# Weight refill, token gather and overflow passes of a mixture-of-experts stage put in another order

## The chip, the cores and the metric

One core of one Trainium2 chip runs the whole layer in one launch. The metric is device time in microseconds (us), the median of several runs. The profiled execution is one more run, recorded by the hardware profiler; its rows are quoted with times from the start of its span.

## What is computed

An encoder layer over 768 tokens (a sequence of 512 and one of 256) of width 1024, in f32: a mixer (latent attention with 4 heads, and multi-scale pooling) with a residual, and then a mixture of 32 experts. Only the second half matters here:

```python
h = x + token_mixer(rms_norm(x, g_attn_norm), ...)          # ends with concat(attn, pool) @ w_out
a = rms_norm(h, g_ffn_norm)
# top-1 of 4 groups, then top-2 of the 8 experts of that group; two experts for each token
for e in range(32):
    hdn = silu(a @ w_gate[e]) * (a @ w_up[e])                # 1024 -> 256
    y = y + combine[:, e:e+1] * (hdn @ w_down[e])            # 256 -> 1024
out = h + y
```

## The kernel before

Each engine runs its own program, written out by hand; the order of an engine's work is the order in the file, and engines meet at semaphores (`wait_ge`, `then_inc`). PE multiplies, DVE and ACT copy and do the arithmetic, POOL issues the indirect DMAs, SP issues the weight loads.

**Output product and routing.** `for i in range(NT)` runs over 6 tiles of 128 tokens. For each tile PE makes the output product in two halves (`out_part`), transposes h, makes the router's logits of the tile before (L738), and then `slots(i - 2)` and `more_slots(i - 2)` (L755, L765): small one-hot products that add up, over all tiles, a table of which token sits in which slot of which expert. Their operands `slot_a` (made by DVE in `slot_of`) and `slot_b` (made by ACT in `slot_gates`) have one buffer each, so tile i's can only be made when the products of tile i - 1 are done. After the loop come the last logits, `slots(4)`, `more_slots(4)`, `ranks(5)`, `slots(5)`, the totals, `more_slots(5)`.

**From table to gather.** After the last `slots`, DVE runs `slot_of`, `table_place`, and then `slot_tables`: two column copies of token numbers (L1398), two of gate factors (L1402), and one constant (L1407). Each counts `idx_done` up by one. POOL waits for `idx_done` 5 and issues the gather of the first expert pair's token rows (L1562).

**Expert stage.** Experts are worked in 16 pairs (j and j + 16), 64 slots for each expert, so a pass fills 128 rows. For pair j, PE runs `gate_up` (L817, 64 matmuls: 32 for gate, then 32 for up), the transposes of the next pair's gathered rows (L804), `hidden_transposes` (L824), `down` (L833). ACT and DVE make silu, hidden and the copies; POOL adds the result rows to the output in DRAM by an accumulating indirect DMA (L1581) and gathers the rows of pair j + 2. If an expert of the pair has more than 64 tokens, an **overflow pass** follows: the same products once more on `more_rows` with the same weights, `again` in `passes_counter`, after the pair's own `down`. Whether there is one is read at run time from `counts_i`.

**Weights.** Each pair needs 6 transfers of 1 MB (gate, up, down, for two experts). There are three buffers. Pair 0 is loaded early; pairs 1 and 2 from the moment the last tile's h is done (`h_done` 12); pair j from 3 on goes into the buffer of pair j - 3 by `refill` on SP. `load_pair` lets at most three transfers be in flight: transfer n waits until transfer n - 3 has landed (L278). `refill` waits (L456) for `gu_mm` of pair j - 3 and of all its overflow passes before it loads gate and up, and for `y_mm` of both before it loads down:

```python
def used(kind):
    sp.wait_ge(kind(main), j - 2)
    sp.wait_ge(kind(over), passes)
    sp.sem_inc(refill_go, 1)
used(lambda q: q.gu_mm)
load_pair(sp, j, b, range(4))
used(lambda q: q.y_mm)
```

Of the kernel before, what the change touches and what calls it, by code (L numbers as in the profile page):

```python
# [16 lines left out]
P = 128  # L17
# [20 lines left out]
FH = 256  # L38
# [8 lines left out]
NO_TOKEN = 1024  # L47

# [46 lines left out]
def build(nc, a, out):  # L95
# [6 lines left out]
    with ctx:  # L102
# [3 lines left out]
        def region(size, *groups):  # L106

            got = []
            for group in groups:
# [12 lines left out]
         idx_all, idx_more, idx_now, idx_last, gate_all, more_all, gate, gate_rows, g_x) = region(  # L122
            4896,
# [6 lines left out]
             ("g_x", [P, KD], F32)])  # L130
# [22 lines left out]
             ("slot_a", [P, 4, P], F32), ("slot_b", [P, 2, 3, E], F32)],  # L153
# [80 lines left out]
        class PassSignals:  # L234


            def __init__(self, prefix, o):
# [3 lines left out]
                self.gu_mm, self.silu_done = sem(prefix + "gu_mm"), sem(prefix + "silu_done")  # L241
# [15 lines left out]

        units = [(s, hp, qt) for hp in range(2) for s in range(2) for qt in range(TILES[s])]
# [36 lines left out]
        def passes_counter(eng):  # L295


            before = eng.alloc_register("more_before")
            eng.reg_mov(before, 0)

            def run(j, again):
                todo = eng.value_load(counts_i[0:1, 3, bass.ds(j, 1)], min_val=0, max_val=PASSES - 1)
                with eng.If(todo > 0):
                    with eng.Fori(1, todo + 1) as p:
                        n = eng.snap(before)
                        again(n, p)
                        eng.reg_add(before, before, 1)
            return run
# [53 lines left out]
        def _(sp):  # L362
# [84 lines left out]
            def refill(j, b):  # L447
# [9 lines left out]

                used(lambda q: q.gu_mm)
                load_pair(sp, j, b, range(4))
# [13 lines left out]
        def _(pe):  # L473
# [276 lines left out]
            def slots(i):  # L750
# [3 lines left out]
                for c in range(2):  # L754
                    mm = pe.matmul(ps[:, 5, 0:3 * E], slot_a[:, c, :], slot_b[:, c, :, :].rearrange("t n e -> t (n e)"),  # L755
# [3 lines left out]
            def more_slots(i):  # L759

                pe.wait_ge(slot_a_done, 2 * (i + 1))
                if i == NT - 1:
                    pe.wait_ge(idx_done, 5)
                for c in range(2):
                    mm = pe.matmul(ps[:, 5, 128:128 + 3 * E], slot_a[:, 2 + c, :], slot_b[:, c, :, :].rearrange("t n e -> t (n e)"),  # L765
# [3 lines left out]
            for i in range(NT):  # L769
# [7 lines left out]
                if i >= 2:  # L777
                    slots(i - 2)
                    more_slots(i - 2)
# [8 lines left out]
            slots(NT - 2)  # L788
            more_slots(NT - 2)
# [4 lines left out]
            more_slots(NT - 1)  # L794
# [54 lines left out]
            more_passes = passes_counter(pe)  # L849

            def pair(j, i, b, last):

                gate_up(main, b, j)
                if not last:
# [11 lines left out]

                def again(n, p):
                    gather_transposes(over, more_rows[:, :], over.gathered[0], n + 1)
                    gate_up(over, b, n)
                    hidden_transposes(over, n)  # L870
                    pe.wait_ge(main.y_act, j + 1)
                    pe.wait_ge(main.y_dve, j + 1)
                    down(over, b, n)
                    pe.wait_ge(over.y_act, n + 1)
                    pe.wait_ge(over.y_dve, n + 1)

                more_passes(j, again)
# [6 lines left out]
        def _(act):  # L884
# [149 lines left out]
            def slot_gates(i):  # L1034
                act.wait_ge(mask_done, i + 1)
                if i >= 1:
                    act.wait_ge(slot_mm, i)
                    act.wait_ge(more_mm, i)
                for n, scale in ((0, consts[:, C_TOK + i:C_TOK + i + 1]), (2, route_f[:, 404 + i:405 + i])):
                    for c in range(2):  # L1040
                        ins = act.activation(slot_b[:, c, n, :], route_f[:, 224 + E * c:224 + E * (c + 1)], ACT.Copy, scale=scale)
                ins.then_inc(slot_b_done, 1)
                act.wait_ge(wts_done, i + 1)
                for c in range(2):
                    ins = act.activation(slot_b[:, c, 1, :], route_f[:, 224 + E * c:224 + E * (c + 1)], ACT.Copy,
# [18 lines left out]
            store_gates(last)  # L1064

# [10 lines left out]
            def silu(q, n, g):  # L1076
                act.wait_ge(q.gu_mm, n + 1)
                act.wait_ge(q.gate_done, n + 1)
                act.activation(s_act[:, q.o, :], ps[:, 2, 0:FH], ACT.Silu, scale=gate[:, g, 1:2]).then_inc(q.silu_done, 1)  # L1079
# [6 lines left out]
            more_passes = passes_counter(act)  # L1086

            def pair(j, i, b, last):
                silu(main, j, b)
                if not last:  # L1090
                    x_copy(main, j + 1)
                y_copy(main, j, b)

                def again(n, p):
                    x_copy(over, n)
                    silu(over, n, 3)
                    y_copy(over, n, 3)

                more_passes(j, again)
# [6 lines left out]
        def _(dve):  # L1106
# [236 lines left out]
            def slot_of(i):  # L1343
# [11 lines left out]
                if i >= 1:  # L1355
                    dve.wait_ge(slot_mm, i)
                    dve.wait_ge(more_mm, i)
                for n in range(2):
                    for c in range(2):
                        ins = dve.tensor_scalar(slot_a[:, 2 * n + c, :], slot_rank, float(LANE * n), RF[:, 394 + c:395 + c],  # L1360
# [29 lines left out]
            table_place(NT - 1)  # L1390


            dve.wait_ge(slot_mm, NT)

            def slot_tables(at, idx, factors):
                for lane in range(2):
                    r = slice(lane * LANE, (lane + 1) * LANE)
                    dve.tensor_scalar(idx[r, 0:PAIRS], ps[r, 5, at + PAIRS * lane:at + PAIRS * (lane + 1)], no_token[r], None,  # L1398
                                      ALU.add).then_inc(idx_done, 1)
                for lane in range(2):  # L1400
# [5 lines left out]
            slot_tables(0, idx_all, gate_all)  # L1406
# [17 lines left out]
            slot_tables(128, idx_more, more_all)  # L1424
# [17 lines left out]
            def hidden(q, n, g):  # L1442
# [5 lines left out]
                                         in1=ps[:, 2, FH:2 * FH].rearrange("t (p k) -> t p k", k=2),  # L1448
# [11 lines left out]
            more_passes = passes_counter(dve)  # L1460

            def pair(j, i, b, last):
                hidden(main, j, b)
                if not last:
# [5 lines left out]

                def again(n, p):
                    x_copy(over, n)
# [230 lines left out]
```

## Time and profile before

| | us |
|---|---|
| Median of 3 runs | 625.81 |
| The three runs | 623.0, 625.81, 626.37 |
| The profiled execution | 624.22 |
| Its span | 622.6 |
| PE busy in the span | 532.7 |
| DMA: read and written | 131.15 MB and 16.46 MB |

The span runs from the first to the last instruction; 1.6 us lie around it. An engine that is busy is not for that reason the limit: the stages have different limits, and the busy share is an average over them. The lists of waits say who stood still for whom. A table by windows says, for each stretch, how long every engine was busy, the clock that TensorE was granted (PEclk, 1.00 is 2.4 GHz, 0.50 is 1.2 GHz), the mean busy share of the 16 DMA engines, and the GB/s that they moved.

### The profile page before, as it was taken

The numbers are of one execution on the slowest core, as the hardware profiler recorded it, in microseconds if no ns is written. First come the engines' busy times: TensorE is split into PE (matmuls) and PEld (weight loads), VectorE is DVE, ScalarE is ACT, GpSimd is POOL, SyncE is SP. The second block draws the span as 40 slices with busy tenths as digits, with TensorE's granted clock in tenths as the row PEclk, the third lists the DMA queues.
The fourth block names the chain that finished last, engine by engine and source line by source line (L and its number), as shares of the span: only waits on it lengthen the run. The fifth ranks groups of instructions, "written<-read, shape, count | busy, mean of one in ns | idle before, by whom it ended". The sixth has DMA issues, their size and how long they took to land.

```text
span 622.6 us, 9156 instructions
## 1 busy us (share of the span) xinstructions
PE 532.7 (86%) x3140; PEld 378.7 (61%) x3141; DVE 220.4 (35%) x650; ACT 168.9 (27%) x412; POOL 130.6 (21%) x200
## 2 busy tenths in 40 slices
PE   5899999998798989899972888999977997878674
PEld 4788988885344567788852545666545564644341
DVE  4744235224959561555574111112101211110011
ACT  6743343322455421222330211111110211110010
POOL 0132132032333100021114011222211212111111
PEclk9999999999989999999985899999989999898998
DMA  8741100000621019433349969999999999999995
GB/s 337 266 104 35 35 1 1 1 0 1 212 87 47 1 46 390 187 123 106 103 172 356 344 212 411 386 386 375 366 364 416 392 386 384 368 376 380 386 375 123
DMA packets 33437, 140.69 MB, mean 226 GB/s; under 512 B 10488, under 2 KB 11147, under 8 KB 21350
## 3 DMA queue, kind: packets, MB, share of 16 engines
q1 hardware_dynamic: 25776, 124.33, 51.6%
q0 software_dynamic: 5856, 12.60, 8.2%
q10 hardware_dynamic: 1766, 3.25, 1.7%
q8 instruction: 22, 0.36, 0.3%
q14 instruction: 17, 0.14, 0.1%
HBM read 131.15 MB, written 16.46 MB: 237 GB/s over the span
## 4 chain that ended last, share of the span: by engine, by line
PE 44%; DMA 42%; DVE 7%; issue 2%; ACT 2%; SPq 1%; POOL 1%; POOLq 0%
DMA expert_w<-in_w_gate 19%; DMA expert_w<-in_w_up 17%; PE ps L488 8%; PE ps L489 7%; PE ps L493 7%; PE ps L817 4%; PE ps L653 3%; PE ps L594 3%; DMA w_uq_raw<-in_w_uq 2%; DVE p_sb L1245 2%; PE ps L608 2%; DMA x_res<-in_x_prompt 2%; DMA g_rows<-token_rows,idx_all 1%; PE ps L738 1%; PE ps L611 1%
## 5 line engine op out<-in xcount | busy, mean ns | idle before, releaser
L817 PE MATMUL ps<-expert_w,xT 128*64 128x256 f32 x1152 | 135.4, 392 | 19.8 <-DMA expert_w<-in_w_gate 10.3
L817 PEld LDWEIGHTS ps<-expert_w,xT 128*64 128x64 f32 x1152 | 98.9, 142 | 60.4 <-issue 31.9
L833 PE MATMUL ps<-expert_w,hT 128*64 128x512 f32 x272 | 65.5, 624 | 15.3 <-DMA expert_w<-in_w_down 9.3
L1446 DVE SCALAR_TENSOR_TENSOR hid<-s_act,gate,ps 128x256 f32<-128x256 f32 x18 | 12.0, 665 | 148.8 <-ACT s_act L1079 148.8
L1581 POOL DMA_INDIRECT out<-y_sb,idx_now x17 | 27.2, 1601 | 173.1 <-issue 141.6
L833 PEld LDWEIGHTS ps<-expert_w,hT 128*64 128x64 f32 x272 | 22.5, 142 | 47.4 <-issue 45.0
L1079 ACT ACTIVATE s_act<-ps,gate 128x256 f32<-128x256 f32 x18 | 8.5, 474 | 138.7 <-PE ps L817 138.7
L488 PE MATMUL ps<-w_in_hi,aT_hi 128*128 128x384 f32 (+2 forms) x120 | 43.7, 369 | 0.0
L489 PE MATMUL ps<-w_in_lo,aT_hi 128*128 128x384 f32 (+2 forms) x120 | 40.8, 345 | 0.0
L1458 DVE COPY y_sb<-ps 128x512 f32<-128x512 f32 x18 | 12.5, 692 | 79.1 <-PE ps L833 75.1
L1084 ACT ACTIVATE y_sb<-ps 128x512 f32<-128x512 f32 x18 | 10.7, 597 | 80.5 <-PE ps L833 76.6
L1073 ACT ACTIVATE xT<-ps,g_x 128x128 f32<-128x128 f32 x72 | 20.6, 368 | 27.4 <-PE ps L804 27.4
L804 PE MATMUL ps<-consts_sb,g_rows 128*128 128x128 f32 x128 | 19.4, 297 | 8.7 <-DMA g_rows<-token_rows,idx_all 8.7
L1533 POOL TENSOR_TENSOR w_out_lo<-w_out_raw,w_out_hi 128x1024 fp32r<-128x1024 f32 x8 | 19.0, 2377 | 34.1 <-ACT w_out_hi L986 34.1
L804 PEld LDWEIGHTS ps<-consts_sb,g_rows 128*128 128x128 f32 x128 | 16.1, 196 | 14.7 <-DMA g_rows<-token_rows,idx_all 8.9
L493 PE MATMUL ps<-w_in_hi,aT_lo 128*128 128x384 f32 (+2 forms) x120 | 24.3, 344 | 0.0
L489 PEld LDWEIGHTS ps<-w_in_lo,aT_hi 128*128 128x128 f32 x120 | 22.6, 188 | 2.7 <-issue 1.2
L488 PEld LDWEIGHTS ps<-w_in_hi,aT_hi 128*128 128x128 f32 x120 | 22.6, 188 | 2.7 <-issue 1.2
L1549 POOL TENSOR_SCALAR route_f<-route_f 128x1 f32<-128x1 f32 x6 | 2.4, 392 | 100.8 <-ACT h_junk L1013 100.8
L1282 DVE TENSOR_TENSOR h_sb<-ps,x_res 128x512 f32<-128x512 f32 x12 | 8.3, 691 | 40.0 <-PE ps L493 19.5
L594 PE MATMUL ps<-w_ukv_sb,cT_kv 128*128 128x512 f32 x48 | 21.6, 592 | 0.0
L493 PEld LDWEIGHTS ps<-w_in_hi,aT_lo 128*128 128x128 f32 x120 | 20.6, 188 | 1.6
(229 smaller groups left out, 923.0 us busy)
## 6 DMA issues: line engine op xcount, KB each, us to landing
expert_w<-in_w_gate SPq DMA_DIRECT2D x32, 1024.0 KB, 9.3
expert_w<-in_w_up SPq DMA_DIRECT2D x32, 1024.0 KB, 9.0
expert_w<-in_w_down SPq DMA_DIRECT2D x30, 1024.0 KB, 9.8
w_in_raw<-in_w_in SPq DMA_DIRECT2D x8, 608.0 KB, 9.9
w_out_raw<-in_w_out SPq DMA_DIRECT2D x8, 512.0 KB, 3.6
out<-h_sb SPq DMA_DIRECT2D x6, 512.0 KB, 4.5
token_rows<-h_sb ACTq DMA_DIRECT2D x6, 512.0 KB, 4.9
x_sb<-in_x_prompt SPq DMA_DIRECT2D x4, 512.0 KB, 11.7
```

The lines of the kernel that those rows point to most:

```text
L488: pe.matmul(dst, l_hi(k), r_hi(k), start=(first and k == ks[0]), stop=False)
L489: pe.matmul(dst, l_hi(k), r_lo(k), start=False, stop=False)
L493: mm = pe.matmul(dst, l_lo(k), r_hi(k), start=False, stop=(last and k == ks[-1]))
L594: mm = pe.matmul(ps[:, 5 + n, :], cT_kv[:, k, :], w_ukv[:, k, n * 512:(n + 1) * 512], start=(k == 0), stop=(k == KKV - 1))
L653: mm = pe.matmul(ps[:, 6 + u, 0:SEQS[s]], v_sb[:, FIRST[s] + c, h * DV:(h + 1) * DV], pT[:, u, c, 0:SEQS[s]], start=(c == 0), stop=(c == T ...
L804: mm = pe.transpose(ps[:, banks + k // 4, (k % 4) * P:(k % 4 + 1) * P], blocks[:, k, :], ident)
L817: mm = pe.matmul(ps[r, 2, g * FH:(g + 1) * FH], xT[:, q.o, k, r], w_gu(b, lane, k, g), start=(k == 0), stop=(k == KD - 1))
L833: mm = pe.matmul(ps[r, 4 + half, :], hT[:, q.o, k, r], w_dn(b, lane, k, half), start=(k == 0), stop=(k == 1))
L1073: ins = act.activation(xT[:, q.o, k, :], ps[:, bank, k * P:(k + 1) * P], ACT.Copy, scale=g_x[:, k:k + 1])
L1458: dve.tensor_copy(y_sb[:, buf, 512:1024], ps[:, 5, :]).then_inc(q.y_dve, 1)
L1533: pool.tensor_tensor(w_out_lo[:, k, :], w_out_raw[k % 3][:, :], w_out_hi[:, k, :].bitcast(F32), ALU.subtract).then_inc(w_out_lo_done, 1)
L1581: pool.indirect_dma_start(out=out, out_offset=bass.IndirectOffsetOnAxis(ap=idx, axis=0), in_=y_sb[:, buf, :], in_offset=None, compute_op=A ...
```

## The change

Six edits, in the order of the file.

1. **Refill in three steps.** The first half of `gate_up` signals `g_mm` of its own. `refill` loads the gate weights after `g_mm`, up after `gu_mm`, down after `y_mm`.
2. **Slot operands get five buffers** (`SLOT_BUFS`), and the slot products leave the tile loop: only tile 0's stay, in the last trip. `slots(1)` to `slots(4)` come after the last logits, `more_slots(1)` to `more_slots(5)` after the totals.
3. **Token columns first.** `slot_tables` is cut in two: `slot_tokens` comes directly after the last slot product, then `table_place`, then `slot_factors`. POOL waits for `idx_done` 2 instead of 5.
4. **Overflow products moved up.** The first overflow pass is cut in two. `opening` (transposes and `gate_up` of the overflow rows on PE, the copies and silu on ACT, the copies and hidden on DVE) comes directly after the pair's own `gate_up`; `closing` (`hidden_transposes`, `down`, copies of the result) after the pair's own `down`. Each half has a run-time condition of its own.
5. **A bank of its own** for the gate and up results of the overflow pass (6 in place of 2).
6. **A small Silu** on ACT after the last routing step, ahead of the expert stage.

```diff
+SLOT_BUFS = NT - 1
...
-            def run(j, again):
+            def first(j, opening):
                 todo = eng.value_load(counts_i[0:1, 3, bass.ds(j, 1)], min_val=0, max_val=PASSES - 1)
                 with eng.If(todo > 0):
-                    with eng.Fori(1, todo + 1) as p:
-                        n = eng.snap(before)
-                        again(n, p)
-                        eng.reg_add(before, before, 1)
-            return run
+                    opening(eng.snap(before))
+                return todo
+
+            def rest(todo, closing, again):
+                with eng.If(todo > 0):
+                    closing(eng.snap(before))
+                    eng.reg_add(before, before, 1)
+                    with eng.If(todo > 1):
+                        with eng.Fori(1, todo) as p:
+                            again(eng.snap(before))
+                            eng.reg_add(before, before, 1)
+            return first, rest
...
+                used(lambda q: q.g_mm)
+                load_pair(sp, j, b, range(2))
                 used(lambda q: q.gu_mm)
-                load_pair(sp, j, b, range(4))
+                load_pair(sp, j, b, range(2, 4))
                 used(lambda q: q.y_mm)
...
-                if i >= 2:
-                    slots(i - 2)
-                    more_slots(i - 2)
+                if i == NT - 1:
+                    slots(0)
+                    more_slots(0)
...
-            slots(NT - 2)
-            more_slots(NT - 2)
+            for i in range(1, NT - 1):
+                slots(i)
             ranks(NT - 1)
             slots(NT - 1)
             pe.wait_ge(pos_done, NT)
             pe.matmul(ps[:, 6, 128:128 + E], ones_bf, m_sum[:, 0, :], start=True, stop=True).then_inc(total_mm, 1)
-            more_slots(NT - 1)
+            for i in range(1, NT):
+                more_slots(i)
...
-                            mm = pe.matmul(ps[r, 2, g * FH:(g + 1) * FH], xT[:, q.o, k, r], w_gu(b, lane, k, g),
+                            mm = pe.matmul(ps[r, GU_BANK[q.o], g * FH:(g + 1) * FH], xT[:, q.o, k, r], w_gu(b, lane, k, g),
                                            start=(k == 0), stop=(k == KD - 1))
-                mm.then_inc(q.gu_mm, 1)
+                    mm.then_inc((q.g_mm, q.gu_mm)[g], 1)
...
+                def opening(n):
+                    gather_transposes(over, more_rows[:, :], over.gathered[0], n + 1)
+                    gate_up(over, b, n)
+
+                def closing(n):
+                    hidden_transposes(over, n)
+                    pe.wait_ge(main.y_act, j + 1)
+                    pe.wait_ge(main.y_dve, j + 1)
+                    down(over, b, n)
+                    pe.wait_ge(over.y_act, n + 1)
+                    pe.wait_ge(over.y_dve, n + 1)
...
+                todo = first_pass(j, opening)
                 if not last:
                     nb = (b + 1) % 3
                     gather_transposes(main, g_rows[:, nb, :], main.gathered[nb], i + 1 if b < 2 else i + 2)
...
-                more_passes(j, again)
+                rest_passes(todo, closing, again)
...
+            act.activation(warm[:, :], no_token, ACT.Silu)
...
-            table_place(NT - 1)
-
-
             dve.wait_ge(slot_mm, NT)
...
-            slot_tables(0, idx_all, gate_all)
+            slot_tokens(0, idx_all)
+            table_place(NT - 1)
+            slot_factors(0, gate_all)
...
-            pool.wait_ge(idx_done, 5)
+            pool.wait_ge(idx_done, 2)
```

ACT and DVE get the same `first_pass` and `rest_passes` around their own halves: on DVE `opening` is `x_copy(over)` and `hidden(over)`, on ACT `x_copy(over)` and `silu(over)`.

## Rows read from the trace of the kernel before

**Rows 1.** Waits of SP's DMA queue: who, total us, times, longest.

```profile
SPq L278 <- DMA expert_w<-in_w_gate: 85.0, 31, 5.1
...
SPq L456 <- PE ps L817: 13.4, 2, 11.7
```

**Rows 2.** Windows: stretch, length, PE, PEld, DVE, ACT, POOL, PEclk, DMA share, GB/s.

```profile
360.00:371.00 11.00, 7.89 (x68) 4.94 (x70) 1.77 (x3) 1.62 (x5) 1.62 (x1) 1.00 0.52 122
362.00:366.00 4.00, 4.00 (x40) 2.66 (x38) 0.00 (x0) 0.00 (x0) 0.25 (x1) 1.00 0.80 136
400.00:440.00 40.00, 37.65 (x279) 24.33 (x276) 6.94 (x15) 6.64 (x18) 9.21 (x12) 1.00 1.02 384
```

**Rows 3.** Timeline of SP: start, length of the issue, line, transfer.

```profile
368.72 0.90 SPq L278 DMA_DIRECT2D expert_w<-in_w_gate  x2
...
400.98 4.04 SPq L278 DMA_DIRECT2D expert_w<-in_w_gate  x2
...
588.67 4.67 SPq L278 DMA_DIRECT2D expert_w<-in_w_gate  x2
```

**Rows 4.** Chain of work that ended last: start, us, what; tile 3's slot products.

```profile
310.99 0.50 PE ps L755 x4
311.48 0.45 PE ps L765 x4
```

**Rows 5.** Timeline from the last residual to the gathers: start, us, engine, line.

```profile
317.92 0.69 DVE L1282 TENSOR_TENSOR h_sb<-ps,x_res 128x512 f32<-128x512 f32 x1 [2.56 <-PE ps L493]
...
325.40 0.21 PE L747 MATMUL ps<-m_sum,bf_consts 128*128 128x32 bf16 x1 [2.65 <-DVE m_sum L1320]
...
327.42 1.17 PE L755 MATMUL ps<-slot_b,slot_a 128*128 128x96 f32 x4 [1.77 <-DVE slot_a L1360]
...
329.02 0.49 DVE L1398 TENSOR_SCALAR idx_all<-ps,consts_sb 64x16 int32<-64x16 f32 x2
...
329.98 0.15 DVE L1407 CAST idx_all<-consts_sb 128x1 int32<-128x1 f32 x1
...
331.14 1.07 POOL L1562 DMA_INDIRECT g_rows<-token_rows,idx_all  x1 [8.06 <-DVE idx_all L1407]
...
335.36 1.02 POOL L1562 DMA_INDIRECT more_rows<-token_rows,idx_now  x1 [0.96 <-POOL idx_now L1610]
```

**Rows 6.** Timeline: pair 0, its overflow pass, and pair 1.

```profile
343.24 1.28 ACT L1079 ACT_TABLE_LOAD   x1
...
352.86 1.16 PE L804 MATMUL ps<-consts_sb,g_rows 128*128 128x128 f32 x8
...
355.25 3.65 PE L833 MATMUL ps<-expert_w,hT 128*64 128x512 f32 x16 [0.61 <-DVE hT L1453]
...
360.63 1.62 POOL L1581 DMA_INDIRECT out<-y_sb,idx_now  x1 [8.78 <-DVE y_sb L1458]
...
361.23 7.13 PE L817 MATMUL ps<-expert_w,xT 128*64 128x256 f32 x64 [1.23 <-ACT xT L1073]
...
370.67 3.65 PE L833 MATMUL ps<-expert_w,hT 128*64 128x512 f32 x16 [0.61 <-DVE hT L1453]
...
375.77 7.13 PE L817 MATMUL ps<-expert_w,xT 128*64 128x256 f32 x64 [1.45 <-DMA expert_w<-in_w_gate]
```

**Rows 7.** PE's products of later pairs; pair 6's overflow rows; landing times of that gather.

```profile
401.54 7.11 PE L817 MATMUL ps<-expert_w,xT 128*64 128x256 f32 x64
...
414.42 7.11 PE L817 MATMUL ps<-expert_w,xT 128*64 128x256 f32 x64
...
455.23 1.16 PE L804 MATMUL ps<-consts_sb,more_rows 128*128 128x128 f32 x8 [1.99 <-DMA more_rows<-token_rows,idx_now]
...
DMA to landing us min/median/max: 10.1/10.6/11.0
```

**Rows 8.** DMA queues in the stretch from 475 to 530 us: packets, MB, share.

```profile
q1 hardware_dynamic: 2628, 19.15, 84.5%
q0 software_dynamic: 1152, 2.42, 17.3%
```

More of the change, by code:

```diff
@@ L121, in build @@
         (consts, bf_consts, gains, tok_ids, neg_half, idx_pos, counts_i, m_sum, w_router, g_router,
-         idx_all, idx_more, idx_now, idx_last, gate_all, more_all, gate, gate_rows, g_x) = region(
-            4896,
+         idx_all, idx_more, idx_now, idx_last, gate_all, more_all, gate, gate_rows, g_x, warm) = region(
+            4928,
             [("consts_sb", [P, C_W], F32), ("bf_consts", [P, 2, P], BF16), ("gains", [P, N_VEC], F32),
@@ L847, in down_halves, with again @@
                     mm.then_inc(main.y_mm, 1)
-            more_passes = passes_counter(pe)
+            first_pass, rest_passes = passes_counter(pe)
             def pair(j, i, b, last):
                 gate_up(main, b, j)
+                def opening(n):
[8 more added lines that the diff above has]
+                    pe.wait_ge(over.y_dve, n + 1)
+                def again(n):
+                    opening(n)
+                    closing(n)
+                todo = first_pass(j, opening)
                 if not last:
@@ L1044, in slot_gates @@
                 for c in range(2):
-                    ins = act.activation(slot_b[:, c, 1, :], route_f[:, 224 + E * c:224 + E * (c + 1)], ACT.Copy,
+                    ins = act.activation(slot_b[:, i % SLOT_BUFS, c, 1, :], route_f[:, 224 + E * c:224 + E * (c + 1)], ACT.Copy,
                                          scale=route_f[:, 410 + c:411 + c])
@@ L1078, in silu @@
                 act.wait_ge(q.gate_done, n + 1)
-                act.activation(s_act[:, q.o, :], ps[:, 2, 0:FH], ACT.Silu, scale=gate[:, g, 1:2]).then_inc(q.silu_done, 1)
+                act.activation(s_act[:, q.o, :], ps[:, GU_BANK[q.o], 0:FH], ACT.Silu, scale=gate[:, g, 1:2]).then_inc(q.silu_done, 1)
             def y_copy(q, n, buf):
@@ L1084, in y_copy, with opening, closing, again @@
                 act.activation(y_sb[:, buf, 0:512], ps[:, 4, :], ACT.Copy).then_inc(q.y_act, 1)
-            more_passes = passes_counter(act)
+            first_pass, rest_passes = passes_counter(act)
             def pair(j, i, b, last):
                 silu(main, j, b)
+                def opening(n):
+                    x_copy(over, n)
+                    silu(over, n, 3)
+                def closing(n):
+                    y_copy(over, n, 3)
+                def again(n):
+                    opening(n)
+                    closing(n)
+                todo = first_pass(j, opening)
                 if not last:
@@ L1092, in pair @@
                 y_copy(main, j, b)
[L1094 to L1099, printed above, removed]
+                rest_passes(todo, closing, again)
             x_copy(main, 0)
@@ L1423, in _ @@
             dve.wait_ge(more_mm, NT)
-            slot_tables(128, idx_more, more_all)
+            slot_tokens(128, idx_more)
+            slot_factors(128, more_all)
             for lane in range(2):
@@ L1458, in y_copy, with opening, closing, again @@
                 dve.tensor_copy(y_sb[:, buf, 512:1024], ps[:, 5, :]).then_inc(q.y_dve, 1)
-            more_passes = passes_counter(dve)
+            first_pass, rest_passes = passes_counter(dve)
             def pair(j, i, b, last):
                 hidden(main, j, b)
+                def opening(n):
+                    x_copy(over, n)
+                    hidden(over, n, 3)
+                def closing(n):
+                    hT_copy(over, n)
+                    y_copy(over, n, 3)
+                def again(n):
+                    opening(n)
+                    closing(n)
+                todo = first_pass(j, opening)
                 if not last:
@@ L1469, in pair @@
                 y_copy(main, j, b, last)
-                def again(n, p):
-                    x_copy(over, n)
-                    hidden(over, n, 3)
-                    hT_copy(over, n)
-                    y_copy(over, n, 3)
-                more_passes(j, again)
+                rest_passes(todo, closing, again)
             gates(0, 0)
```

44 lines of the change are left out of this document (19 added, 25 removed).

## The prediction

> **What bounds the kernel now.** I read the list of SP's waits first, since SP issues every weight load. Nearly all its waits are at L278, for a transfer of its own to land: the stream of weights waits for itself [rows 1]. Only twice does SP stand at L456 for PE, 13.4 us together, 11.7 of them at once [rows 1]. The timeline of SP says where: pair 3's gate goes out at 368.72 [rows 3], directly behind the `gate_up` of pair 0's overflow pass, which ends at 361.23 + 7.13 = 368.36 [rows 6].
>
> Then I asked what the DMA engines did in that time. From 360 to 371 us their busy share is 0.52, so 11 x 0.48 = 5.3 us of them lie idle; what they do from 362 to 366, with 0.80 busy but only 136 GB/s, is the addition of pair 0's result to the output, issued at 360.63 [rows 2, 6]. So the stream itself stands for about 9 us, from some 361.5 to 370.5, and the addition uses part of the hole. Afterwards the share is 1.02 [rows 2]: there is no more to gain there by order alone. From 400.98 to 588.67 ten pairs are issued, 18.77 us for each [rows 3], while PE needs 414.42 - 401.54 = 12.88 us for one [rows 7]. From pair 3 on the stream sets the end; PE only matters where it holds a buffer back. Ahead of it stands the tile loop, where the chain of waits runs through PE alone, and both slot products are links of it [rows 4]. The loads of pairs 1 and 2 begin when the loop's last residual is done, at 317.92 + 0.69 = 318.6 [rows 5], so whatever shortens the loop moves the whole stream.
>
> **The change part by part.** Times are those of the execution before until I take the loop's gain off.
>
> *Slot products out of the loop.* On the chain the two take 0.50 + 0.45 = 0.95 us in a tile [rows 4]. Tiles 2, 3 and 4 lose them; tile 5 keeps as many as it had (tile 0's in place of tile 3's). Gain 3 x 0.95 = **2.85 us**. DVE has room for it: it waited 2.56 us for PE before the last residual [rows 5]. What was taken out comes back behind the loop: four products ahead of `ranks(5)` where there were two. At 1.17 us for one [rows 5], two more take 2.3 us, and PE stood 2.65 us there for DVE [rows 5]. So nothing is lost, or 2 us of the gather if the cover failed; the stream would not notice (below). Bounds for the loop: 1.9 (one tile meets another wait) to 2.85.
>
> *Token columns first.* The columns were made at 329.02, because `table_place` ran first, though the last slot product ended at 327.42 + 1.17 = 328.59 [rows 5]. Now they can end at 328.65 + 0.49 = 329.1, and POOL waits for them, not for the constant that ended at 330.13 [rows 5]: the gather starts 1.0 us earlier, at about 330.1 in place of 331.14 [rows 5]. That moves pair 0's products on PE, not the stream. `more_slots` pays: five in place of one at the end, 4 x 1.17 = 4.7 us [rows 5], and behind them stand DVE's overflow columns and then the gather of the overflow rows: 335.36 + 4.7 - 1.0 = 339.1, landing by 11.0 at 350.1 [rows 5, 7]. POOL's slot-table scatters queued behind it move as far, and so does the gather of pair 2's rows, which is wanted only after pair 1's `gate_up`. PE wants the overflow rows when pair 0's `gate_up` ends, at 352.86 - 1.0 = 351.9 [rows 6]. So the cover is under 2 us; if it fails, PE stands by the difference.
>
> *Overflow moved up, gate refilled on its own signal.* From 351.9: transposes 1.16, copies 1.23 as before [rows 6], so the overflow `gate_up` starts at 354.3; half of 7.13 later, at 357.9, its gate half is done, and at 361.4 all of it. SP can issue pair 3's gate at about 358.2 instead of 368.7. The transfers of pair 2 run until about 361.5, so the 9 us hole closes. The margin is 3 us, and it is also what would absorb a late overflow gather.
>
> What is late next is pair 3's down, which still waits for the result products of pair 0 and of its overflow pass. Pair 0's own needs, after 361.4, what it needed before, 355.25 + 3.65 - 352.86 = 6.0 us [rows 6]: 367.4. `closing` needs transposes and a copy behind DVE's copy of the result, at most the 370.67 - 368.36 = 2.3 us of before, which included silu and hidden [rows 6]; I take 1.5. Then 3.65: done at 372.6. Gate and up are 4.2 MB, at 384 GB/s [rows 2] 10.9 us, so they run dry at 372.4, and the first bytes of down come some 1.8 us after SP is released (368.72 to about 370.5, rows 3 and 2): 374.4. The stream stands 2 us. But the addition of pair 0's result, which followed its product by 360.63 - 358.90 = 1.7 us [rows 6], is issued at 369.1 and falls into this gap. I take 0.8 us of new idle time; ends 0.3 and 3.
>
> So of the 5.3 us of idle engines, 4.5 are won. Lower end 5.3 - 3 = 2.3; upper end the whole hole, 9 us, if the addition costs nothing when it runs beside the loads. I stay near the lower measure since the addition alone kept the engines 0.80 busy for 4 us [rows 2], time that has to be found somewhere. The Trainium skill says the same in "DMA: Bandwidth & Descriptors", section "Issuing engines are not separate DMA queues": transfers from SP and from GpSimd run on the same 16 engines and interleave. By that rule the addition is only displaced and the gain is 4.5; without it, 9.
>
> *The rest.* Pair 4's gate needs pair 1's, which PE starts about 1 us after 372.6; half of 7.13 later is 377.2, before the stream wants it (374.4 + 5.5 for 2 MB of down). Pair 6's overflow pass now makes PE wait for its gather before pair 6's own hidden; before it waited 1.99 us after it [rows 7]. PE loses some 6 us there, covered by two buffers of lead, at 18.77 - 12.88 = 5.9 us for each pair. The Silu on ACT moves a table load of 1.28 us that ran at 343.24 under pair 0's `gate_up` [rows 6]: nothing. The bank of its own: nothing, it allows the new order. The second condition for each pair on PE, ACT and DVE: the nearest row is the end of an overflow pass with its loop, from 370.67 + 3.65 = 374.3 to 375.77 [rows 6], 1.45 us including the copy of the result; so 0 to 1 us, hidden under 5.9 us of slack but not behind the last pair, where I take 0 since the transposes of hidden run meanwhile.
>
> **Sum.** 2.85 + 4.5 = 7.35 us. The profiled execution took 624.22 (a span of 622.6 and 1.6 around it), so its like would take 616.9. The three runs have a mean of 625.06, and their median 625.81 lies above both; I put the sum against the mean: **617.7 us**.
>
> **The rivals.** *The whole hole is won* (the addition fits beside the loads): 2.85 + 9 = 11.9, 613.2. For it: 384 GB/s at share 1.02 does not say that the engines are at their peak in bytes. Against it: share 0.80 for the addition alone. *Only the loop's gain arrives*: the overflow rows land late, or the down of pair 3 releases so late that the hole only moves from gate to down. This needs `closing` to end 5 us later than worked out: 2.85, 622.2, which counts as no change. For it: four engines hand over one after the other in `closing`. *Slower*: the second condition stalls. PE, ACT and DVE each take a jump over some hundred instructions between gate/up and hidden, in each of 16 pairs. It decides when it costs more than the 5.9 us that a pair has to spare; at 7 us it costs 12 x 1.1 = 13 us, and 7 behind the last pair, less 7.35: 638. Against it: the old condition jumped over the same pass in 14 of 16 pairs, and PE's products follow each other at 12.88 us with all jumps in it [rows 7]; from 475 to 530 us no queue but the weights' and POOL's moved a packet [rows 8], so nothing was fetched for a jump. The Trainium skill warns of just this, in "Runtime: NRT & Kernel Launch", section "Instruction fetch mechanics": a taken branch to a place outside the pages held makes the engine fetch before it goes on. The trace of before shows none in the loop, for a smaller loop.
>
> **How the numbers follow.** Forecast 0.68, the whole hole 0.14, only the loop 0.13, slower 0.05. The forecast's own ends are 617.7 + 1 + 2.2 = 620.9 (loop 1.9, new idle 3) and about 615. I give 612.5 to 622.5, which takes in both neighbours and leaves out the slower case and little more. About 0.5% (3.1 us) is what a measurement of this kernel can tell from no change: faster by more 0.82, within it 0.13, slower 0.05.
>
> **What would show it.** In the profile after: the slot products gone from the chain of the loop and its end near 315.8; SP's 11.7 us wait at L456 gone, with a wait of 1 to 5 us for the result product (L833) in its place; the DMA share near 1 where the hole was; 18 to 19 us for each pair as before. A loop no shorter, or a hole in front of pair 3's gate, would prove me wrong; a gain over 10 us would say that the addition is free beside the loads.

## The result, and the profile after

| | kernel before | changed kernel |
|---|---|---|
| median of 8 runs | 624.68 us | 621.28 us |
| ratio, 95% interval | 1 | 0.9931 [0.9909, 0.9953], so 4.3 us less (2.9 to 5.7) |
| profiled execution (span) | 624.22 (622.6) | 617.01 (615.4) |

The ratio, with its interval, is estimated from the runs of both kernels and is not the quotient of the two medians, which lie 3.4 us apart. The change is faster, and 621.28 lies in the range given, but 3.6 us above the forecast of 617.7 and above 620.9, the upper end that the prediction gave to the forecast itself. The profiled execution, at 617.01, seems to hit the 616.9 worked out for it. It is the lowest of the eight (617.01 to 623.25), so its trace shows the changed kernel at its best, and part of what follows is why the others take longer.

**The loop and the columns.** The timeline of the changed kernel around the loop's end (start, us, engine, line, operation, in brackets the idle time before it and what ended that):

```profile
314.22 0.69 DVE L1310 TENSOR_TENSOR h_sb<-ps,x_res 128x512 f32<-128x512 f32 x1 [2.90 <-PE ps L505]
...
326.42 1.07 POOL L1599 DMA_INDIRECT g_rows<-token_rows,idx_all  x1 [7.05 <-DVE idx_all L1423]
...
327.65 4.22 PE L777 MATMUL ps<-slot_b,slot_a 128*128 128x96 f32 x20 [0.51 <-DVE idx_all L1436]
...
335.13 1.02 POOL L1599 DMA_INDIRECT more_rows<-token_rows,idx_now  x1 [0.96 <-POOL idx_now L1647]
```

The last residual stands at 314.22 where it stood at 317.92 [rows 5]: 3.70 us earlier. Not all of that is the loop. The second product of the logits gives a tile's period, first before the change, then after:

```profile
265.11 1.87 PE L738 MATMUL ps<-w_router,a2T 128*128 128x36 f32 x16
...
309.12 1.87 PE L738 MATMUL ps<-w_router,a2T 128*128 128x36 f32 x16
```

```profile
263.93 1.87 PE L750 MATMUL ps<-w_router,a2T 128*128 128x36 f32 x16
...
305.39 1.87 PE L750 MATMUL ps<-w_router,a2T 128*128 128x36 f32 x16
```

Three tiles lie between the two lines of each: 14.67 us for one before, 13.82 after, 0.85 less. That makes 2.55; the other 1.15 of the 3.70 lie ahead of these tiles, where the change moved nothing. From the last residual to the gather of pair 0's rows it is 12.20 us now and was 13.22 [rows 5]: the columns are worth 1.0, as worked out. The five `more_slots` take 4.22 us, and the overflow gather goes out at 335.13, about when it did before: I had worked out 339.1 less the loop's gain, which with the 3.70 of this execution is 335.4.

**The hole.** Windows of the changed kernel (columns as in [rows 2], DMA share and GB/s last), then the timeline of its weight loads on SP, of PE, and of POOL's addition:

```profile
360.00:371.00 11.00, 8.56 (x50) 3.78 (x48) 1.71 (x3) 1.20 (x2) 1.62 (x1) 1.00 1.02 360
400.00:440.00 40.00, 35.97 (x270) 23.62 (x268) 7.07 (x16) 6.34 (x18) 9.20 (x12) 1.00 1.02 380
```

```profile
353.73 3.93 SPq L281 DMA_DIRECT2D expert_w<-in_w_gate  x2
...
367.76 0.85 SPq L281 DMA_DIRECT2D expert_w<-in_w_down  x2
373.14 2.36 SPq L281 DMA_DIRECT2D expert_w<-in_w_gate  x2
```

```profile
338.54 8.63 PE L830 MATMUL ps<-expert_w,xT 128*64 128x256 f32 x64 [1.24 <-ACT xT L1094]
347.10 1.17 PE L817 MATMUL ps<-consts_sb,more_rows 128*128 128x128 f32 x8
349.68 7.13 PE L830 MATMUL ps<-expert_w,xT 128*64 128x256 f32 x64 [1.41 <-DVE xT L1465]
...
363.95 3.65 PE L846 MATMUL ps<-expert_w,hT 128*64 128x512 f32 x16 [0.83 <-DVE hT L1483]
369.21 7.13 PE L830 MATMUL ps<-expert_w,xT 128*64 128x256 f32 x64 [1.60 <-DVE y_sb L1488]
```

```profile
364.48 1.62 POOL L1618 DMA_INDIRECT out<-y_sb,idx_now  x1 [15.10 <-DVE y_sb L1488]
```

Pair 3's gate goes out at 353.73, in the middle of the overflow `gate_up` (349.68), where it went out at 368.72 [rows 3]. The share in the hole is 1.02 where it was 0.52 [rows 2]. Pair 3's down follows `closing`'s product at 367.6, and the addition runs at 364.48 beside the loads; in that stretch 360 GB/s are moved, 20 less than from 400 to 440 us at the same share. The rule of the Trainium skill that the prediction drew on ("DMA: Bandwidth & Descriptors", section "Issuing engines are not separate DMA queues") says that both use the same 16 engines and interleave; the share of 1.02 with both at work agrees.

**The end.** SP's 11.7 us wait [rows 1] is gone; what it waits for PE now is spread over the whole stage (total, times, longest):

```profile
SPq L466 <- PE ps L846: 11.1, 5, 5.2
SPq L466 <- PE ps L830: 7.1, 5, 3.5
```

Next I compared what PE waits for from pair 4's `gate_up` to pair 15's, first before the change (414 to 606 us), then after (412 to 601):

```profile
PE ps L817 <- DMA expert_w<-in_w_gate: 8.8, 5, 3.2
PE ps L833 <- DMA expert_w<-in_w_down: 8.7, 6, 2.1
PE ps L817 <- DMA expert_w<-in_w_up: 5.9, 5, 1.5
PE ps L833 <- DVE hT L1453: 3.6, 6, 0.6
PE ps L804 <- DMA more_rows<-token_rows,idx_now: 2.0, 1, 2.0
```

```profile
PE ps L846 <- DVE hT L1483: 9.2, 8, 1.3
PE ps L817 <- DMA more_rows<-token_rows,idx_now: 7.7, 1, 7.7
PE ps L846 <- DMA expert_w<-in_w_down: 4.1, 4, 1.1
PE ps L817 <- DMA g_rows<-token_rows,idx_now: 4.0, 1, 4.0
```

Before, PE waited 8.8 + 8.7 + 5.9 = 23.4 us for weights: that was its whole reserve against the stream. After, 4.1 us are left. DVE's copies took 5.6 of it, pair 6's overflow rows 5.7, a late gather behind them 4.0. The rest is shown by the stretch from the start of pair 4's `gate_up` to the start of pair 15's (columns as in [rows 2]), before and after:

```profile
414.42:600.92 186.50, 154.40 (x1082) 97.17 (x1079) 28.60 (x60) 27.17 (x73) 36.81 (x48) 0.96 1.01 383
```

```profile
412.58:593.59 181.01, 151.48 (x1082) 96.60 (x1080) 29.54 (x59) 26.68 (x72) 36.80 (x48) 0.94 1.01 385
```

The same 1082 products keep PE busy 2.9 us less, so over the whole stretch the products cost no more than before. But PE goes through it 5.5 us sooner: that part of the reserve went into an earlier end. The chain of work that ended last shows the same: before, it came to the last pair through the transfer of its up weights; now it goes through PE and DVE pair by pair.

### The profile page after: what moved, and what is told of

Same layout as the page of the kernel before. It is cut to its first block, busy times and chain, and to the rows that moved or that the text cites. A ratio compares the mean times of both kernels' runs of the same rounds, so it can differ in the third digit from the quotient of the medians.

```text
span 615.4 us, 9210 instructions
## 1 busy us (share of the span) xinstructions
PE 532.2 (86%) x3140; PEld 381.6 (62%) x3141; DVE 219.0 (36%) x650; ACT 169.5 (28%) x413; POOL 130.6 (21%) x200
## 4 chain that ended last, share of the span: by engine, by line
PE 49%; DMA 36%; DVE 6%; SPq 3%; issue 2%; ACT 1%; POOL 1%; DVEq 1%; POOLq 0%
DMA expert_w<-in_w_down 17%; DMA expert_w<-in_w_up 15%; PE ps L500 8%; PE ps L501 7%; PE ps L505 7%; PE ps L830 7%; PE ps L846 5%; PE ps L665 3%; DMA q_x<-in_g_k_head 3%; PE ps L606 2%; PE ps L620 2%; DMA x_res<-in_x_prompt 2%; SPq L404 1%; PE ps L750 1%; PE ps L652 1%
## 5 line engine op out<-in xcount | busy, mean ns | idle before, releaser
L830 PE MATMUL ps<-expert_w,xT 128*64 128x256 f32 x1152 | 131.3, 386 | 8.6 <-DVE y_sb L1488 3.4
L1310 DVE TENSOR_TENSOR h_sb<-ps,x_res 128x512 f32<-128x512 f32 x12 | 8.3, 691 | 38.4 <-PE ps L505 17.3
L620 PE MATMUL ps<-kT,qT 128*128 128x512 f32 (+1 forms) x48 | 20.9, 561 | 0.8 <-DVE rT L1249 0.8
```

The source lines that it names most:

```text
L620: pe.matmul(ps[:, bank + u, 0:n], qT[:, h, q], kT[:, h, keys], start=True, stop=False)
L830: mm = pe.matmul(ps[r, GU_BANK[q.o], g * FH:(g + 1) * FH], xT[:, q.o, k, r], w_gu(b, lane, k, g), start=(k == 0), stop=(k == KD - 1))
```

## What the theories were

The expectations below name three. *A*: the stream sets the end, and the added conditions and pair 6's early overflow pass are hidden, as predicted. *B*: PE's chain has become longer, by some 0.5 us per pair and several at pair 6, and now sets the end itself. *C*: PE stops for its own instructions in some executions, where the loop over the pairs has grown. Ratios are against the kernel before, timed on the same chip in the same batch.

## Experiments

**The changed kernel again**, no edit.

> The changed kernel once more, beside the others on one chip, and a second trace of it. Theory A (the stream of weights sets the end; the second condition for each pair and the wait for pair 6's overflow rows are hidden): about 4 us under the kernel before in time, and a trace in which PE waits for weights in the last pairs. Theory B (PE's own chain has grown, by 0.5 us in each pair and by some 6 us at pair 6, and PE reaches the end last): the same time, but PE's products follow each other without a wait for weights from about pair 9 to the end, and SP waits for PE at L466 now and then.

Measured: 622.45 us, 0.9925 [0.9891, 0.9959]; profiled at 622.48. This execution differs in one thing (timeline of PE, a window, and SP's loads):

```profile
370.40 2.81 PE L830 MATMUL ps<-expert_w,xT 128*64 128x256 f32 x24 [1.73 <-DVE y_sb L1488]
376.08 6.22 PE L830 MATMUL ps<-expert_w,xT 128*64 128x256 f32 x40 [2.87 <-issue]
...
391.68 3.67 PE L830 MATMUL ps<-expert_w,xT 128*64 128x256 f32 x32 [2.75 <-issue]
```

```profile
376.00:380.00 4.00, 3.92 (x24) 2.37 (x26) 0.00 (x0) 0.00 (x0) 0.00 (x0) 0.64 0.47 132
```

```profile
368.81 0.86 SPq L281 DMA_DIRECT2D expert_w<-in_w_down  x2
377.43 0.86 SPq L281 DMA_DIRECT2D expert_w<-in_w_gate  x2
```

PE stops 2.87 us after 24 of pair 1's 64 gate/up products, with no wait that the profile shows ("issue"), and again in pair 2. Pair 4's gate hangs on pair 1's gate products: it goes out at 377.43 instead of 373.14, and the DMA share falls to 0.47 there. The hole that was closed in front of pair 3's gate opens again in front of pair 4's. At the end PE waits for weights, 0.86 us for pair 15's up and 0.39 for its down, so the stream is last by a little, as A has it; from pair 9 to 14 PE waits for weights only once, 1.16 us, as B has it. This execution doesn't decide between the two.

**The loop alone**: the kernel before with the slot products taken out of the loop, nothing else.

```diff
+SLOT_BUFS = NT - 1
...
-                if i >= 2:
-                    slots(i - 2)
-                    more_slots(i - 2)
+                if i == NT - 1:
+                    slots(0)
+                    more_slots(0)
```

> The kernel before with the slot products' move alone (five buffers, the products behind the loop). Both theories: three tiles shorter by 0.85 us each, so 2.5 us under the kernel before, about 0.996 of it; the hole in front of pair 3's gate stays at about 9 us of stream. If less arrives, the loop's gain is lost behind the loop.

Measured: 622.28 us, 0.9941 [0.9913, 0.9968], 3.7 us less (2 to 5.4). The term of 2.85 arrives, and the hole stays: from 357 to 368 us, the stretch of the hole moved up with the loop's end, the DMA share is 0.54.

**The overflow pass whole again**: the changed kernel, but the first pass runs uncut behind its pair's own `down`, under one condition.

```diff
-                todo = first_pass(j, opening)
...
-                rest_passes(todo, closing, again)
+                whole_pass(j, again)
```

> The changed kernel with every overflow pass whole again behind its pair's own down product, and one condition for each pair, as in the kernel before; the rest of the change stays. Theory A: the hole in front of pair 3's gate comes back but for half of the overflow gate_up (3.6 us), so 3 to 4 us slower than the changed kernel, about 0.998 of the kernel before. Theory B: the hole costs the same, but PE is back at 12.9 us for a pair and at 2 us of wait at pair 6, which wins most of it back: within 1.5 us of the changed kernel, about 0.993 to 0.995.

Measured: 618.6 us, 0.9883 [0.9844, 0.9922]. Both expectations missed (0.998, and 0.993 to 0.995): without the early overflow products the kernel isn't slower; if anything it is faster. Pair 3's gate goes out at 360.59, on `g_mm` of the overflow pass: 44.7 us behind the first gate load of the stage, where it was 49.7 before and 38.4 after the change. The window of that stretch, and the same stretch moved up by the 3.1 us by which the first gate load came earlier:

```profile
360.00:371.00 11.00, 9.12 (x54) 4.12 (x48) 1.08 (x2) 0.47 (x1) 0.00 (x0) 0.84 0.95 351
356.90:367.90 11.00, 9.12 (x72) 5.24 (x70) 1.08 (x2) 0.47 (x1) 0.47 (x1) 0.93 0.91 286
```

The share is 0.95, or 0.91, where it was 0.52 [rows 2]: the gate's own signal closes most of the hole without the move. And PE keeps its reserve: in 411 to 603 us it waits 7.3 + 7.0 + 3.8 = 18.1 us for weights, 1.8 for pair 6's overflow rows.

**The same kernel on another occasion.**

> The changed kernel with the overflow pass whole behind its pair's own down product, the same kernel as in an earlier run (0.988 of the kernel before), on another occasion. If that order is really better than the changed kernel's (0.9925 and 0.9931), it stands again at 0.986 to 0.991; if the earlier difference was scatter between occasions, at 0.992 to 0.995.

Measured: 619.44 us, 0.9914 [0.9884, 0.9943], between the two expectations. The two runs of this kernel (0.9883, 0.9914) lie below the two of the changed kernel (0.9931, 0.9925), but the intervals overlap. So no run shows a gain by the move; that it costs some 2 us is likely and not shown.

**Cut only for pair 0**: pair 6 and all later pairs keep the whole pass.

```diff
-                todo = first_pass(j, opening)
+                split = isinstance(j, int) and j == 0
+                if split:
+                    todo = first_pass(j, opening)
...
```

> The changed kernel with the overflow pass cut in two for pair 0 alone; all other pairs keep theirs whole behind their own down product, with one condition. Theory A: as the changed kernel, within 1 us. Theory B: PE needs 12.9 us for a pair instead of 13.4 and waits 2 us instead of 7.7 at pair 6, so the end is the stream's again: 2 to 4 us faster than the changed kernel, about 0.987 of the kernel before.

Measured: 620.56 us, 0.991 [0.9876, 0.9943], between the two expectations. The period of later pairs is back at 12.87 us, but this execution has a stop, after the same 24 products of pair 1 (40 of the 64 follow it), and the share from 377 to 380 us falls to 0.37:

```profile
376.99 4.54 PE L837 MATMUL ps<-expert_w,xT 128*64 128x256 f32 x40 [2.61 <-issue]
```

**Less code**: the changed kernel, and the one cut for pair 0 only (there for pair 0 alone), without the loop for third and further passes. The first leaves out all such passes, the second those of pair 0.

```diff
-                    with eng.If(todo > 1):
-                        with eng.Fori(1, todo) as p:
-                            again(eng.snap(before))
-                            eng.reg_add(before, before, 1)
```

> The changed kernel without the loop for a third and later pass of a pair (which these inputs do not need; that part of the computation is left out). The order stays: opening, own down, closing, in every pair. Theory C (PE stands still where it jumps over code that must be fetched again: 28 instruction packets in place of 22, and stops of 2.6 to 2.9 us inside pair 1's and pair 2's gate_up with no releaser): 22 or 23 packets, no such stops, pair 4's gate 2 to 4 us earlier, 2 to 3 us faster than the changed kernel. Theory B (the second condition and pair 6's wait): the packets do not matter, PE's 13.4 us for a pair and 8 us of wait at pair 6 stay, and so does the time, within 1 us of the changed kernel.

> As the kernel with the pass cut in two for pair 0 alone, but without pair 0's loop for a third and later pass (left out of the computation; these inputs do not need it). Theory C: the stop of 2.6 us inside pair 1's gate_up goes, pair 4's gate goes out some 3 us earlier, 2 to 3 us faster than that kernel, and about 1 us faster than the kernel with no pass cut at all: about 0.987 of the kernel before. Theory B: as that kernel, 0.991.

Measured: 618.65 us, 0.99 [0.987, 0.993], and 617.97 us, 0.9891 [0.9851, 0.9931]. The instruction queue moves 22 packets in both instead of 28 and 23, and no stop shows in the one execution profiled of each. Against the longer kernels (0.9931 and 0.9925; 0.991) that is 1.2 to 1.9 us less, with overlapping intervals. In the first, PE is the limit as in the changed kernel: its period is 13.41, it waits 7.9 us for pair 6's overflow rows, and 1.1 + 0.3 for weights from pair 4 on. So B is seen at work in it; for C the trace speaks, and the times don't contradict it.

**The refill in two steps**: the kernel with the whole pass, where the gate waits for `gu_mm` again.

```diff
-                used(lambda q: q.g_mm)
-                load_pair(sp, j, b, range(2))
                 used(lambda q: q.gu_mm)
-                load_pair(sp, j, b, range(2, 4))
+                load_pair(sp, j, b, range(4))
```

> The kernel with no overflow pass cut, and with the refill back at two steps (gate waits for the end of gate_up again). If the gate's own signal is what that kernel wins beside the loop: pair 3's gate goes out 3.6 us later, the hole grows by 3.6 us, and the time by 2.5 to 3.6 us: about 0.993 of the kernel before. If the stream's hole is not what counts: no difference.

Measured: 622.79 us, 0.9956 [0.9932, 0.998]. The hole is back:

```profile
360.00:371.00 11.00, 9.12 (x52) 4.12 (x48) 1.08 (x2) 0.47 (x1) 0.00 (x0) 0.84 0.62 220
```

The share is 0.62 where the same kernel with the signal had 0.95. Against 0.9883 and 0.9914, 0.9956 is 2.6 to 4.6 us; the first interval lies apart from it, the second overlaps it at the edge. The traces agree: from the first gate load to the last down load it is 281.65 us here, 278.82 and 278.13 in the two runs with the signal. That is the price of the gate's own signal; the 4.5 us of the prediction lie at its upper end.

**Columns late**: the kernel with the whole pass, but `table_place` ahead of the token columns and POOL waiting for `idx_done` 5.

```diff
+            table_place(NT - 1)
             dve.wait_ge(slot_mm, NT)
...
             slot_tokens(0, idx_all)
-            table_place(NT - 1)
...
-            pool.wait_ge(idx_done, 2)
+            pool.wait_ge(idx_done, 5)
```

> The kernel with no overflow pass cut, and with the table's token columns after table_place again and the gather behind idx_done 5. There PE's pair 0 decides when pair 3's gate goes out, so the 1.0 us of the earlier gather should count in full: 1 us slower than that kernel, about 0.990 of the kernel before. If PE's pair 0 does not decide: no difference.

Measured: 620.58 us, 0.9932 [0.9909, 0.9955]. It lies 1.1 to 3 us above the runs with early columns, with overlapping intervals. Where pair 0's products decide when pair 3's gate is released, the 1.0 us is passed on to the stream; that it is, the times suggest and the traces don't: pair 3's gate goes out 46.6 us behind the first gate load instead of 44.7, but the last down load 278.95 us behind it, against 278.82 and 278.13.

**The count read early**: the changed kernel, but each engine reads a pair's count of overflow passes ahead of its `gate_up`, `silu` or `hidden`.

```diff
+                todo = more_count(j)
                 hidden(main, j, b)
...
-                todo = first_pass(j, opening)
+                first_pass(todo, opening)
```

> The changed kernel with one thing moved: the read of a pair's count of overflow passes stands ahead of that pair's gate/up products (TensorE), Silu (ScalarE) and hidden product (VectorE), and not behind them; both conditions stay. If TensorE's 0.53 us more per pair is the wait for that read between VectorE's hidden product and its next step, the per-pair period goes from 13.41 us back towards 12.9, the wait of gate on 'issue' (4.7 us, 13 times) goes, and the time falls by up to 3 us, to about 0.988 of the kernel before. If the cost is the jump over the body itself, the period stays at 13.4 and the time within 1 us of the changed kernel's 621 to 622.5. Stops of TensorE inside pair 1's or 2's gate/up products may occur as before in either case.

Measured: 620.87 us, 0.9934 [0.9908, 0.996]. The cause of the longer period is found, but the time that was to come with it (0.988) didn't. First the chain that ended last, of the changed kernel, inside one pair (start, us, what):

```profile
587.84 0.07 DVE hid L1476
...
587.94 0.31 DVEq L305
...
588.29 0.19 DVEq L305
...
588.57 0.06 DVEq L306
...
590.14 3.65 PE ps L846 x16
```

L305 reads the count, L306 is the condition: 0.31 + 0.19 + 0.06 = 0.56 us between DVE's hidden product and its next step. Then PE's down products late in the changed kernel, and in the one that reads early:

```profile
563.32 3.65 PE L846 MATMUL ps<-expert_w,hT 128*64 128x512 f32 x16 [1.15 <-DVE hT L1483]
```

```profile
526.93 3.65 PE L847 MATMUL ps<-expert_w,hT 128*64 128x512 f32 x16 [0.61 <-DVE hT L1486]
```

The wait falls from 1.15 to 0.61, and the period from 13.41 us to 12.87. But pair 6 comes earlier to rows that don't, and PE stops four times, 8.5 us in all:

```profile
457.09 1.97 PE L818 MATMUL ps<-consts_sb,more_rows 128*128 128x128 f32 x8 [9.05 <-DMA more_rows<-token_rows,idx_now]
...
483.58 7.13 PE L831 MATMUL ps<-expert_w,xT 128*64 128x256 f32 x64 [2.54 <-issue]
```

**The count read early, the pass whole.** The same edit on the kernel with the whole pass.

> The changed kernel with the overflow pass whole behind its pair's own down product (one condition per pair), and with the read of the count ahead of the pair's products as in the run beside it. Its period is 12.9 us already, so both theories of that period expect 618 to 619 us, the time of the same kernel without the early read, within 1 us. If the read behind the down product held TensorE too, the period falls below 12.8 us and the time to about 617.

Measured: 620.17 us, 0.9923 [0.9893, 0.9953], a little above the 618 to 619 us expected; its period was 12.87 already. This execution has two stops, 2.10 and 2.37 us, though the instruction queue moves 22 packets, as many as before the change, and none of them near the stops (369 to 374.5 us, 469 to 480 us).

## Why the prediction came out so

*The loop: right.* 2.85 us was worked out, the trace shows 2.55 and the loop alone 3.7 (2 to 5.4).

*The hole: right, for another reason.* 4.5 us were to be won and 2.6 to 4.6 were. But I put the gain on two edits together, the gate's own signal and the overflow pass moved up. The signal alone brings most of it. With the whole pass, the overflow `gate_up` stands where it stood, its gate half is done half of 7.13 us, 3.6, ahead of the whole, and the columns give 1.0: some 4.6 of the 5.0 us by which the gate load came earlier against the stream, and enough for a share of 0.95. I never worked out the signal without the move. The stage from the first gate load to the last down load, one execution each, shows what either is worth to the stream:

| | stage, us |
|---|---|
| no signal: kernel before, loop alone, refill in two steps | 281.8, 282.1, 281.7 |
| signal, pass whole, no stop: two runs, columns late | 278.8, 278.1, 279.0 |
| signal, pass cut, no stop: changed kernel, less code, less code and pair 0 only | 275.6, 277.1, 279.3 |
| signal, pass whole, with stops: count read early | 279.7 |
| signal, pass cut, with stops: changed kernel again, pair 0 only, count read early | 283.0, 279.0, 280.2 |

The signal takes some 3 us off. The move takes up to 3 more off where no stop shows, in one execution of three nothing, and with stops the stage is as long as without the move or longer.

*What is late next: right in kind.* Pair 3's down waits for `closing`, by 5.2 us at most, where I named 1 to 5. The new idle time of 0.8 us didn't show in the profiled execution: the share is 1.02.

*Columns: mostly right.* The gather moves by 1.0, as worked out. "That moves PE, not the stream" fits badly with 0.9932 against 0.9883 and 0.9914, though the runs don't settle it. The overflow gather was in time: PE had no wait for it at 347.10.

*The second condition: the step that failed.* I took 0 to 1 us, "hidden under 5.9 us of slack", and 0 behind the last pair. It measures 0.56 us on DVE in each pair. The size was right and the cover was wrong. 5.9 us is by how much the stream is slower than PE in one pair. PE doesn't have that in hand: it starts pair 4 behind the stream and has to make up for that first, and then for pair 6's overflow pass. Its reserve is the sum of its waits for weights, 23.4 us in all twelve pairs together, and the same view of the kernel before shows it.

*Pair 6: the same step.* The loss of "some 6 us" was right for the wait (2.0 before, 7.7 after). The cover was again counted by the pair. I had also put nothing on the wait of 4.00 us for a late gather behind it, and nothing on the slower products behind that wait (last section).

Together they spend the reserve: 23.4 us before, 4.1 after, so that PE stands beside the stream as the limit of the end. The ledger of the profiled execution: the loop's end 3.7 us earlier (1.15 of it not by the change), the stage 6.1 shorter (275.63 against 281.77), and 2.6 given back at the end, where the span closes 24.45 us behind the last issue of down weights, 21.80 before. That is 7.2 of 7.21. That it agrees with the forecast of 7.35 is luck: loop and stage brought more than 2.85 + 4.5, and the end, which the sum had at 0, took it back. In the other profiled execution, with two stops, the loss lies elsewhere: the stage has 283.0 us, and the end 21.9. And in the kernel with the count read early PE's period is back at 12.87, but not the time (0.9934). So the cover failed, but the runs don't show how much of the shortfall is due to it and how much to the stops.

*The rivals.* The slower case had the right mechanism in part. PE does stop without a wait that the profile shows, 2.1 to 3.2 us at a time (once 0.47), one to four times in an execution; I gave 7 us in each pair. The stops occur in some executions, and there they reopen the hole one pair later, which takes away what the early release won. The Trainium skill's rule, in "Runtime: NRT & Kernel Launch", section "Instruction fetch mechanics", is that a jump out of the pages held makes the engine fetch first. For it: 28 instruction packets against 22, the same place of the stop in two kernels, an instruction packet inside each of three stops (2.87, 2.75 and 2.61 us), and no stop in the two kernels without the third-pass loop. Against it: the kernel with the count read early and the pass whole stops with 22 packets and none near, and the changed kernel at its best has 28 and no stop. The prediction's reading that the trace of before shows no fetch in the loop rests on 475 to 530 us alone; from 401 to 475 us, in the loop's first trips, the instruction queues moved eight packets, without a stop. What makes PE stop stays open. *Only the loop's gain arrives* (622.2) is nearer in its number, 0.9 us off where the forecast is 3.6 off, but not as told: `closing` came in time, and the gain of the hole was won and partly spent again. *The whole hole* didn't happen: no kernel gained over 8 us in the median.

Of the 7.35 us forecast, 4.3 arrived (3.4 by the medians). What most likely holds back the rest is the move of the overflow products: the kernel without it took 618.6 and 619.44 us, 5.4 to 7.3 less than before, with the loop and the hole in it. Its medians are the lowest of those tried that compute all passes.

## What to carry to other kernels

To cover a cost on one engine by the slowness of another, add up what that engine waits for the other over the whole stage; the difference of their periods is not in hand until the lag is made up. A signal of its own for half of a product can bring what a reordering was meant to bring, so work out each alone before the sum. And a read of a run-time count between two steps of a chain lengthens it: moving it ahead took 0.54 us off PE's period here, but nothing off the time, so a shorter chain has to be measured at the end.

## What the runs showed of the hardware

In the changed kernel PE came back from its two longest waits in the expert loop at a lower granted clock. The waits of pair 6 and of the late gather, with the clock in the windows behind them (third column from the right; 1.00 is the higher of the two levels, 2.4 GHz):

```profile
454.21 1.97 PE L817 MATMUL ps<-consts_sb,more_rows 128*128 128x128 f32 x8 [7.69 <-DMA more_rows<-token_rows,idx_now]
457.42 8.92 PE L830 MATMUL ps<-expert_w,xT 128*64 128x256 f32 x64 [1.24 <-ACT xT L1094]
...
503.55 1.97 PE L817 MATMUL ps<-consts_sb,g_rows 128*128 128x128 f32 x8 [4.00 <-DMA g_rows<-token_rows,idx_now]
...
506.72 6.40 PE L846 MATMUL ps<-expert_w,hT 128*64 128x512 f32 x16 [0.78 <-DMA expert_w<-in_w_down]
```

```profile
454.00:466.00 12.00, 10.55 (x72) 6.85 (x72) 0.69 (x1) 1.15 (x4) 0.00 (x0) 0.70 0.99 398
504.00:513.00 9.00, 8.22 (x28) 3.70 (x28) 1.02 (x2) 1.15 (x4) 0.00 (x0) 0.54 1.02 386
603.00:609.00 6.00, 5.35 (x16) 1.98 (x16) 0.26 (x1) 0.60 (x1) 1.51 (x1) 0.72 0.05 13
```

The first two waits, of 7.69 and 4.00 us, were followed by products that took 0.81 + 1.79 and 0.81 + 2.75 us more than the 1.16, 7.13 and 3.65 that the same tiles take at 1.00. So the wait of 4.00 us cost PE 7.56. How long the wait was doesn't decide it alone. At the same place of pair 6 PE waited 1.99 us before the change, and `gate_up` behind it was slow too:

```profile
457.62 8.81 PE L817 MATMUL ps<-expert_w,xT 128*64 128x256 f32 x64 [1.23 <-ACT xT L1073]
```

With the pass whole it waited 1.80 us there, and `gate_up` took 7.13. The last down products of the changed kernel ran at a mean clock of 0.72 and took 5.35 us, where 3.65 is usual, with nothing behind them to hide it.
